# A new order of turns in the delta-rule stage of a two-block model, an interleaved start of the output projection, and later weight splits

### What is the reference?

```
def first_block(x, c, ...):
    mod = (silu(c) @ w_ada + b_ada)                    # 6 x 1024: shift1, scale1, gate1, shift2, scale2, gate2
    h = rms_norm(x, norm1_w) * (1 + scale1) + shift1
    x = x + gate1 * hybrid_mixer(h, ...)
    h = rms_norm(x, norm2_w) * (1 + scale2) + shift2
    x = x + gate2 * (silu(h @ w_gate) * (h @ w_up)) @ w_down
    return rms_norm(x, norm_f_w)

def hybrid_mixer(h, ...):
    p = h @ w_in                                       # 28 column tiles of 128, and a, b
    qkv = silu(causal_depthwise_conv(p[..., :1536], conv_qkv_w))
    o = gated_delta_rule_chunked(l2(q), l2(k), v, g, beta)   # 8 chunks of 64, 4 heads of 128; scan over chunks
    y_gdn = rms_norm(o, gdn_norm_w) * silu(z)
    y_sc = sc_b * causal_depthwise_conv(sc_c * sc_h, conv_short_w)
    return concat([y_gdn, y_sc]) @ w_out               # 8 column tiles of 128
```

### What was edited?

The string TURNS1 is replaced by another of the same length with the same number of each letter, so every engine does the same steps in another order. In the old one the first p or q stands after 71 of the 174 letters r, the last s after 165; in the new one the first p or q stands after 13, the last s after 112, and the letters l move to the front. Second, the remaining halves of the first three output slabs are taken in turn, a step of each (`alternate`), and no longer one slab after the other (`finish`). Third, in ScalarE's loop over the output tiles the split of slab m + 3 no longer stands ahead of the wait for tile m; slab m + 2 is split ahead of tile m, from m = 1 on.

```diff
 TURNS1 = (
-    "wrvwrrwrkrrrrrrtrrwrxrwrxrurwrrtvxrrkwrxrurwrvwrrrktrrxrrxrrurvrrxtrrxrrurvrrrrtrrrrrurrvrrtrkrrrrrr"
-    "rtrxxrxrrxrrrrxpwuplvlplllxwlxrrlqlwlqrlrqlllrlrulrvrlurwqqppqqqqvrrpqpppqrqprqrrqrqprwqpqqpqqrqpqtq"
-    "xpqqrrrpqqppqqppxqprqpqppqqqrpquqqpvqqppqrpqpqrpqpqpprpqpqqpprppwrpwwwpxxrprxpxrprpuvrppxsrusrvxsrss"
-    "rrurwvsxqssxrssgrrgsxgpsgsppprpspsrrrrptsuppsvspprssgrrqrqqpqqrqqqprrqrruqrpvqwgqrgrqrqgprqrqqpqqpqp"
-    "ppwqpwpwqqpqrpprruwrvpqppqqqrppqprqrqpqqppqrprpppqppqqpqqpqrprrtrupvqprqqpqqppsqqrsrsrssrrsuwwrrvsrw"
-    "swrssgrrgsgrsrgsrssrttwuwwstvxxtwrosrwsorssgrrgrgrrgrroror"
+    "wlvwllllwrlrlrlrlrllllrlrlrklrrxrtxrruwqxvpqrxqqrrprpprrptrqruxqqqqvpppprxrrrqrprrtrupqrwvrxrrwrxkrr"
+    "rwrtwrurwrvkrqpqrrprrtrqurpvqrqpqpqqqpqpppqpqqpqppqpqqpqppqprqpqpqqpqppqpqqpqppqppqrppqprqpqprqptkqp"
+    "prrqqsrsrsrssrrsrsrstrssggxxsgxpsqxsgxursvsrrxsprursrxppvsppxpppssgrrxguwrrgqvrrqqrqqrwqqqrrprprrwup"
+    "qvrwrqrwqprqrrrprrtqpqprppqppqpqqqgpqppqpqqpqppqpqqpqrpqpqppqpqqpqppqppqqpqqpqrppqprqpqppsqqssqqrssr"
+    "rswwrswwsxxxxrsgrsrrugvxsgrsurgsvxrssrrruwsxvrsrsxrssgrrgrgxrrrtgrurvrrrrrrruwrwvrwrwrrrrrruwrvrrrrr"
+    "rrrurtvrrrrrrrruwrwvrwrwrrrrruwtvtwtwrtxwroxrwroorrrorrrrr"
 )
...
         weave(TURNS1, r=project_rest(), l=l2_sums(4), p=prepare(0), q=prepare(1), s=scan(), g=gate())
 
-        for g in out2:
-            finish(g)
+        alternate(*out2)
         for m in range(3, 8):
...
         for m in range(8):
-            split_to(CUT["w_out", 0] + m + 3)
+            if m:
+                begin("w_out", m)
             ae.wait_ge(*wo_x.at(m))
             square(1, m, NM)
         rstd(1, T1)
```

### Where does the old version spend its time?

The page is one execution under the profiler, slowest core; times in us unless marked ns, Lnnn a source line. Parts: engine busy times, 40 slices in busy tenths (PEclk is TensorE's granted clock), DMA queues, the critical chain, the costliest instruction groups (busy, mean ns, idle before and its releaser), DMA issues.

```text
span 1969.1 us, 32734 instructions
## 1 busy us (share of the span) xinstructions
PE 1892.1 (96%) x13848; PEld 1618.7 (82%) x13848; DVE 688.7 (35%) x1066; ACT 688.7 (35%) x1048; POOL 960.6 (49%) x1262
## 2 busy tenths in 40 slices
PE   5999999999999999999999999998999899999998
PEld 4777887677888888999999999997776678888886
DVE  6466564222111011232220025666776432222101
ACT  3653222332322234222222233426665442222222
POOL 3553222645545565655555555543332655555553
PEclk8999998999999999999999999999999999999999
DMA  7243421323332332332232242210001423332321
GB/s 298 75 144 134 140 77 34 107 78 143 123 97 89 93 96 80 103 92 92 86 92 90 89 144 86 81 33 8 3 3 38 146 86 97 93 96 91 97 95 66
DMA packets 54690, 182.75 MB, mean 93 GB/s; under 512 B 6512, under 2 KB 6768, under 8 KB 54416
## 3 DMA queue, kind: packets, MB, share of 16 engines
q1 hardware_dynamic: 54544, 180.65, 28.5%
HBM read 175.39 MB, written 5.24 MB: 92 GB/s over the span
## 4 chain that ended last, share of the span: by engine, by line
PE 88%; DVE 4%; DMA 3%; ACT 2%; issue 2%; POOL 1%; SPq 0%; DVEq 0%; ACTq 0%
PE PS L533 74%; PE PS L655 4%; POOL WL L2274 1%; DMA ADA<-w_ada 1%; PE PS L1054 1%; PE PS L1049 1%; PE PS L1071 1%; DMA RAWS<-w_f0g 1%; DMA xsave<-X 1%; PE PS L797 0%; PE PS L568 0%; PE PS L790 0%; PE PS L794 0%; PE PS L1059 0%; PE PS L782 0%
## 5 line engine op out<-in xcount | busy, mean ns | idle before, releaser
L2274 POOL TENSOR_TENSOR WL<-RAWS,WH 128x256 fp32r<-128x256 f32 x1074 | 827.8, 802 | 738.4 <-ACT WH L1767 738.0
L533 PE MATMUL PS<-HH,WH 128*128 128x264 f32 (+2 forms) x2184 | 665.9, 346 | 31.5 <-POOL WL L2274 13.1
L533 PE MATMUL PS<-HL,WH 128*128 128x264 f32 (+2 forms) x2184 | 655.2, 342 | 0.0
L533 PE MATMUL PS<-HH,WL 128*128 128x264 f32 (+2 forms) x2184 | 653.2, 341 | 0.0
L1767 ACT ACTIVATE WH<-RAWS 128x1024 fp32r<-128x1024 f32 (+2 forms) x275 | 283.9, 1034 | 515.9 <-PE PS L533 436.5
L533 PEld LDWEIGHTS PS<-HH,WH 128*128 128x128 f32 (+1 forms) x2184 | 377.2, 190 | 95.1 <-issue 29.0
L533 PEld LDWEIGHTS PS<-HH,WL 128*128 128x128 f32 (+1 forms) x2184 | 378.1, 190 | 48.6 <-issue 0.6
L533 PEld LDWEIGHTS PS<-HL,WH 128*128 128x128 f32 (+1 forms) x2184 | 378.1, 190 | 48.0 <-issue 1.6
L533 PE MATMUL PS<-IHf,WH 128*128 128x512 f32 (+1 forms) x704 | 209.4, 338 | 0.0
L533 PE MATMUL PS<-IHf,WL 128*128 128x512 f32 (+1 forms) x704 | 209.3, 338 | 0.0
L533 PE MATMUL PS<-ILf,WH 128*128 128x512 f32 (+1 forms) x704 | 209.2, 338 | 0.0
(11 more groups left out here) (487 smaller groups left out, 1718.4 us busy)
## 6 DMA issues: line engine op xcount, KB each, us to landing
RAWS<-w_w_in SPq DMA_DIRECT2D x52, 512.0 KB, 3.6
RAWS<-w_ada SPq DMA_DIRECT2D x32, 512.0 KB, 4.5
RAWS<-w_f0g SPq DMA_DIRECT2D x22, 512.0 KB, 3.6
RAWS<-w_f0u SPq DMA_DIRECT2D x22, 512.0 KB, 3.6
RAWS<-w_f1g SPq DMA_DIRECT2D x22, 512.0 KB, 3.5
RAWS<-w_f1u SPq DMA_DIRECT2D x22, 512.0 KB, 3.5
RAWS<-w_f2g SPq DMA_DIRECT2D x22, 512.0 KB, 3.5
RAWS<-w_f2u SPq DMA_DIRECT2D x22, 512.0 KB, 3.5
```

Source lines behind the costliest of these rows:

```text
L533: ins = te.matmul(ps[0:m, q, o:o + b - a] if len(halves) > 1 else ps[0:m, o:o + b - a], w[:, k * m:k * m + m], v[:, k0 + k, a:b], start=fi ...
L2274: ins = ge.tensor_tensor(WL[s % NS][:, p], RAW[i % NR][:, p], WH[s % NS][:, p].bitcast(f32), ALU.subtract)
```

### How long did it take before?

| what | value |
|---|---|
| time, median of 3 runs | 1969.35 us (1965.66 to 1970.3) |
| time of the profiled execution, and its span | 1970.3 us, 1969.1 us |
| TensorE (PE) busy | 1892.1 us, 96% of the span |
| VectorE (DVE), ScalarE (ACT), GpSimd (POOL) busy | 688.7, 688.7, 960.6 us |
| mean granted TensorE clock | 0.984 |
| TensorE's share of the chain of work that ended last | 88% |
| longest wait of TensorE between 100 and 420 us | 4.0 us, for HL in the norm ahead of the feed-forward |
| ScalarE's squares of output tiles (L1787) | 615 ns each |

### What was predicted before the run?

TensorE was taken to bound the changed stage. The terms -6 + 4 + 1.3 gave about -1 us, put at -2 for a less crowded VectorE: 1967 us, between 1955 and 1978.

### What happened to the run time?

New time over old: 1.0059, so slower.

| kernel | median us (runs) | ratio to the kernel before, 95% interval |
|---|---|---|
| before | 1969.35 (7) | |
| changed | 1980.15 (7) | 1.0059 [1.0041, 1.0077] |

The change made the kernel 0.59% slower, some 11 us. The profiled execution of the changed kernel took 1986.24 us with a span of 1985.0 us, against 1970.3 and 1969.1 before, so the two traces differ by 15.9 us, more than the medians; 3.1 us of that arise ahead of the changed stage (the last eviction of the common part starts at 120.65 against 117.55 us) and belong to the execution, not to the change.

The account below looks back on a forecast made before the run.

Parts of the forecast that it names:

- No matmul is added, so only idle time and clock can move: Changed stage: TensorE bounds it and no matmul is added or removed, so only its idle time and clock can move.
- The new order saves half of 12.5 us of idle time and lost clock: TensorE, 150 to 250 us: of 4.0 us idle and about 8.5 us lost clock, half counted as saved, 6 us.
- The term of -6 us: TensorE, 150 to 250 us: the saving of idle time and lost clock expected from the new order of turns.
- another us for a less crowded VectorE: VectorE, less crowded early under the new order: moved the forecast change from about -1 to -2 us.
- The interleaved slabs bring a wait of about 4 us: Fourth output slab: eviction, square and split take 5.25 us with only 1.4 us to hide in; TensorE waits about 4 us.
- The slow clock behind that wait, put at half of the 2.7 us that one cost behind the norm's wait: After the fourth slab's wait: clock may fall as behind the norm's, 10 us at 0.73, costing 2.7 us; 1.3 us counted.
- The strongest way to the other side, 1976 us: Early TensorE steps meet unready VectorE and ScalarE chains, saving nothing; wait and slow clock cost 4 + 2.7 us; slower: 0.29.

### Why was the prediction wrong?

The forecast was 1967 us, between 1955 and 1978, most likely a little faster; the kernel took 1980.15 us. The main cause has two parts. The new order of turns keeps TensorE's clock at 1.2 GHz for longer in the scan (a granted clock of 0.76 from 200 to 250 us, against 0.93): with the new order alone the kernel took 1972.37 us against 1968.06 (ratio 1.0020 [1.0003, 1.0038]). And taking the three output slabs in turn, with the split of the fourth slab behind the first tile, makes TensorE wait 4.0 us and run slowly behind it: with these alone it took 1974.75 us (1.0037 [1.0021, 1.0053]).

**No matmul is added, so only idle time and clock can move: right.** Of the 250 us from 100 to 350 us TensorE idled 6.2 us before and 6.4 us after the change.

**The new order saves half of 12.5 us of idle time and lost clock: this step failed.** I took both as an amount that a better order can only reduce, and saw no reason for the clock to become worse, since about as many projection steps stand between the small matmuls. In the changed kernel no projection matmul runs for 22.3 us at one place, where the longest such gap in the scan had been 6.9 us; the granted clock is 0.59 in that gap, and in the 50 us around it 0.76 where the kernel before had 0.93. The lost clock, (1 - clock) x 50 us summed over the windows from 100 to 350 us, grew from 8.5 to 20 us in the two traces. The idle time stayed as it was, 6.2 and 6.4 us: old waits went, and two of 2.4 and 2.3 us came at the early start of the preparation, both for VectorE. The term of -6 us, with another us for a less crowded VectorE, measured +4.

That the clock is the cause, and not a wait of the new order, is shown by work that was added. With 21 matmuls of the projection's kind, whose results nobody reads, in and just ahead of that gap the granted clock was 1.00 and the kernel took 1976.69 us, 3.5 us less than the changed one; with the same 21 in a run of plain projection the clock was 0.76 again and it took 1981.77 us. Their place alone is worth 5.1 us in the medians, and between the two traces the lost clock differs by 8.5 us and the idle time by 0.4. What lets the clock fall at just that point is not settled. With the nearly empty column sums in that gap made 64 times wider the median was 1978.86 us (ratio 1.0048 [1.0025, 1.0071]), no different from the changed kernel. But in the fastest execution of that kernel the same 107 matmuls of the gap took 15.4 us at a clock of 0.89, so the length of the gap is in part the slow clock itself, and such a gap does not always hold the clock down.

The Trainium skill's page "TensorE: Matmul & The Clock Gate" says, in the section on the clock gate, that the gate has two states, that the lower is the default and that "activity releases the throttle". The traces agree on the levels, 0.50 and 1.00 in windows of 10 us. The Trainium skill's page "TensorE: Matmul & The Clock Gate", in its section on oscillation, puts the falls in real kernels down to gaps in which TensorE idles. In this scan the clock fell to 0.50 with 10.00 us of every 10 recorded as busy, so the measurement differs from that here.

**The interleaved slabs bring a wait of about 4 us: right.** Eviction, square, split and lower part of the fourth slab, one behind the other, gave the wait that was measured, 4.00 us. With the slabs one after the other and all else as changed the kernel took 1973.69 us and the wait was gone, so the later split alone costs nothing that shows. The interleaving without the later split was not run.

**The slow clock behind that wait, put at half of the 2.7 us that one cost behind the norm's wait: about right.** VectorE's wait for the fourth tile grew from 4.85 to 10.64 us, 5.8 us, of which 4.0 are the wait; 1.8 us are left for the clock. In the median both cost 6.7 us against a forecast of 5.3.

**The strongest way to the other side, 1976 us: the nearest to what happened.** It had the order save nothing, because early steps run into chains of VectorE and ScalarE that are not ready, and the wait come in full. The two waits of 2.4 and 2.3 us for VectorE are such steps, but the idle time as a whole did not grow; what it lacked was the clock that the order itself costs.

The new order also switches ScalarE's table more often: five loads of 1.28 us between 120 and 210 us against one before, since the l2 norms now stand among the convolutions' activations. The Trainium skill's page "ScalarE: Activation LUTs" gives 1283 ns for such a load, in the section on what a load costs, and the trace agrees. The wait of 2.3 us for an activation does not follow directly from these: the last load before it was over at 152.85 us, ScalarE then idled until 157.09 us for VectorE, and the activation that ended the wait, at 160.87 us, had waited for VectorE too.

### What carries over to other kernels?

When small matmuls are moved, look also for the longest stretch without a dense one, not only at how many dense ones stand between them on average, and at the clock there; the granted clock by windows of 10 us shows it, the busy share does not. Work that is spread over several streams so that all end together also gives their buffers back together: count what the next load or split still needs behind the first of them. An added matmul can be cheaper than the clock that it keeps up, so filler work against a control is a quick test for a loss by the clock.

### What did the runs show of the hardware?

The time of one kernel varies by about 1% from execution to execution, and follows the clock. The kernel with the wider column sums ran between 1966.86 and 1986.94 us, its five executions under 1976 us with a mean granted clock of 0.986 or 0.987, the seven above at 0.976 to 0.982. In the fastest of them, which was profiled, the new order took 230.9 us from the last eviction of the first projection half to the end of the third output tile's, where the kernel before took 238.5 us in its trace; the lost clock from 100 to 350 us was 3.5 us against 8.5. A single trace therefore overstates or understates such a change by several us, and the medians decide.
